# Moving the DRAM round trips of index lists and expert weights from the sync engine's queue to the scalar engine's

**Profile.** The page is one execution under the profiler, slowest core; times in us unless marked ns, Lnnn a source line. Parts: engine busy times, 40 slices in busy tenths (PEclk is TensorE's granted clock), DMA queues, the critical chain, the costliest instruction groups (busy, mean ns, idle before and its releaser), DMA issues.

```text
span 3432.6 us, 27814 instructions
## 1 busy us (share of the span) xinstructions
PE 2336.2 (68%) x9232; PEld 988.4 (29%) x9232; DVE 2001.6 (58%) x4670; ACT 561.7 (16%) x995; POOL 1969.6 (57%) x2076
## 2 busy tenths in 40 slices
PE   8998766777767766888767766888876554333334
PEld 6445432232223332243224332324222111000000
DVE  1117966654477766754457767775446888455440
ACT  1422101320011012341011011334101010000000
POOL 1002556665566556766556656666556667777775
PEclk9998887888888887999878888989898667666556
DMA  7446999999999999999999999999999999999998
GB/s 244 147 158 224 350 383 404 406 407 403 404 406 400 385 371 405 408 404 404 404 406 403 399 366 405 407 403 397 405 403 408 403 404 397 407 408 406 406 408 322
DMA packets 448751, 1294.07 MB, mean 377 GB/s; under 512 B 82064, under 2 KB 96408, under 8 KB 448480
## 3 DMA queue, kind: packets, MB, share of 16 engines
q0 software_dynamic: 295712, 1077.31, 79.4%
q1 hardware_dynamic: 152896, 214.99, 17.7%
HBM read 1274.03 MB, written 21.26 MB: 377 GB/s over the span
## 4 chain that ended last, share of the span: by engine, by line
DMA 48%; PE 21%; POOL 15%; issue 8%; DVE 7%; ACT 1%; SPq 1%; POOLq 0%; ACTq 0%; DVEq 0%
DMA v_rows<-in_peer_v,index_turned 23%; DMA u_rows<-in_peer_u,index_all 14%; POOL u_rows L874 7%; POOL v_rows L889 7%; PE sums L1236 7%; DVE u_rows L1761 3%; PE sums L944 3%; DMA idx_dram<-index_all 3%; DMA w_ring<-in_w_in 2%; PE front L985 2%; DMA wts_dram<-expert_wts 2%; DMA v_dram<-v_stage 2%; PE sums L925 2%; PE front L1061 1%; PE sums L967 1%
## 5 line engine op out<-in xcount | busy, mean ns | idle before, releaser
L1761 DVE CUSTOM_DVE_ANT_0 u_rows<-h_held,u_rows 128x1024 f32<-128x1024 f32 x1024 | 1249.2, 1221 | 854.0 <-DMA u_rows<-in_peer_u,index_all 851.5
L889 POOL DMA_INDIRECT v_rows<-in_peer_v,index_turned x1000 | 951.8, 952 | 786.8 <-PE sums L1236 529.6
L874 POOL DMA_INDIRECT u_rows<-in_peer_u,index_all x1024 | 984.9, 962 | 622.5 <-DVE index_all L1671 264.8
L1236 PE MATMUL sums<-v_rows,expert_wts_spread 128*32 128x512 f32 x4000 | 711.0, 847 | 880.1 <-DMA v_rows<-in_peer_v,index_turned 875.1
L1236 PEld LDWEIGHTS sums<-v_rows,expert_wts_spread 128*32 128x32 f32 x4000 | 130.9, 136 | 1326.2 <-DMA v_rows<-in_peer_v,index_turned 938.7
L944 PE MATMUL front<-w_ring,hT 128*128 128x512 f32 x576 | 274.7, 624 | 19.2 <-DMA w_ring<-in_w_in 19.2
L985 PE MATMUL front<-w_ring,h2T 128*128 128x512 f32 x512 | 246.9, 627 | 0.0
L1251 ACT ACT_TABLE_LOAD x91 | 116.8, 1283 | 602.0 <-DVE shifted L1653 256.6
L925 PE MATMUL front<-hT,w_ring 128*128 128x256 f32 x768 | 197.9, 410 | 24.7 <-DMA w_ring<-in_w_in 24.7
L925 PEld LDWEIGHTS front<-hT,w_ring 128*128 128x128 f32 x768 | 154.6, 207 | 87.5 <-issue 65.9
L944 PEld LDWEIGHTS front<-w_ring,hT 128*128 128x128 f32 x576 | 110.5, 200 | 183.7 <-issue 162.0
(11 more groups left out here) (148 smaller groups left out, 2216.8 us busy)
## 6 DMA issues: line engine op xcount, KB each, us to landing
w_ring<-in_w_in SPq DMA_DIRECT2D x80, 1024.0 KB, 12.2
w_ring<-in_peer_w_query SPq DMA_DIRECT2D x32, 1024.0 KB, 15.9
w_ring<-in_w_out SPq DMA_DIRECT2D x16, 1024.0 KB, 11.7
u_rows<-in_peer_u,index_all POOLq DMA_INDIRECT x1024, 11.8
v_rows<-in_peer_v,index_turned POOLq DMA_INDIRECT x1000
ca_bias<-bias_dram SPq DMA_DIRECT2D x32, 320.0 KB, 6.6
w_ring<-in_w_sb_proj SPq DMA_DIRECT2D x8, 1024.0 KB, 11.7
w_ring<-in_w_ca_proj SPq DMA_DIRECT2D x8, 1024.0 KB, 12.4
```

The lines of the kernel that those rows point to most:

```text
L874: pool.indirect_dma_start(u_rows[:, n % RU, :], None, expert_u[0], bass.IndirectOffsetOnAxis(idx[:, chunk, n % GE:n % GE + 1], 0)).then_in ...
L889: pool.indirect_dma_start(rows[:, slot, :], None, expert_v[0], bass.IndirectOffsetOnAxis(idx4[:, chunk, j, at:at + 1], 0)).then_inc(landed ...
L1236: mm = nc.tensor.matmul(sums[j * GE:(j + 1) * GE, a, :], wx[:, chunk % 2, at, j, :], rows[:, v_place(m)[1], a * HALF:(a + 1) * HALF], star ...
L1761: nc.vector.tensor_tensor_reduce(row, held_row, row, 1.0, 0.0, ALU.mult, ALU.add, dots[:, c % 2, n % GE:n % GE + 1]).then_inc(dot_set, 1)
```

**Timings so far.**

| | before |
|---|---|
| time, median of 3 | 3428.01 us |
| the profiled execution's own time | 3434.32 us |
| its span in the profile | 3432.6 us |
| TensorE matmul busy | 2336.2 us (68%) |
| VectorE busy | 2001.6 us (58%) |
| ScalarE busy | 561.7 us (16%) |
| GpSimd busy | 1969.6 us (57%) |
| moved by DMA | 1294.07 MB, 377 GB/s over the span |
| of it the software queue (gathers) | 1077.31 MB, 79.4% of 16 engines' span |
| granted TensorE clock, mean | 0.821 |

**Computes.**

```python
scores = jnp.einsum('thpc,hpnc->thpn', q, keys_f)          # q = h2 @ w_query
top_v, top_i = lax.top_k(scores, 16)                       # two halves of the key
cand_v = top_v[:, :, 0, :, None] + top_v[:, :, 1, None, :]
best_v, best_pos = lax.top_k(cand_v.reshape(...), 16)
expert_idx = jnp.take_along_axis(cand_i, best_pos, axis=-1)
g = jax.nn.softmax(best_v, axis=-1)
u = expert_u[expert_idx]                                   # 128 rows of 4 KB for each token
a = jax.nn.gelu(jnp.einsum('thkd,td->thk', u, xf), approximate=False)
vsel = expert_v[expert_idx]                                # another 128 rows of 4 KB
return jnp.einsum('thk,thkd->td', g * a, vsel)
```

**Patch.** The sync engine no longer issues the round trips. ScalarE does, in two steps. For an index list the store stands at the tick at which the sync engine had it, and the read 4 ticks later; the search of each group has 4 ticks more for this. For the expert weights the store stands at the third slot of a chunk of 32, as before, and the read at the sixth. The waits ahead of the store and of the read are the same ones, now on ScalarE. VectorE still takes the turned weights at the ninth slot.

```diff
+TURN_AFTER = 4
 def q_ticks(gi):
-    return Q_EVERY * QG * blocks(gi) + PIECE_AT
+    return Q_EVERY * QG * blocks(gi) + PIECE_AT + TURN_AFTER
 # sync engine
             def search(gi):
                 for t in range(q_ticks(gi)):
                     load_halves(gi, "search", t)
-                    for m in range(QG * nb):
-                        g, i = m // nb, m % nb
-                        if t == Q_EVERY * m + PIECE_AT + SEARCH_PIECES - 1:
-                            chunk = QG * (b0 + i) + g
-                            c = QG * b0 + m
-                            sp.wait_ge(idx_set, c + 1)
-                            sp.dma_start(idx_dram[chunk], idx[:, chunk, :]).then_inc(idx_out[c % 2], 16)
-                            sp.wait_ge(idx_out[c % 2], 16 * (c // 2 + 1))
-                            sp.dma_start(idx4[:, chunk, :, :], idx_dram[chunk].rearrange(...)).then_inc(idx4_in[c % 2], 16)
                     yield
             def slot(k):
-                if k < NSLOT + 4 and k % GE == 3 and k > GE:
-                    c = k // GE - 1
-                    sp.wait_ge(wts_set, c + 1)
-                    sp.dma_start(wts_dram[c], wts[:, c % 2, :]).then_inc(wts_out[c % 2], 16)
-                    sp.wait_ge(wts_out[c % 2], 16 * (c // 2 + 1))
-                    if c >= 2:
-                        sp.wait_ge(wx_set, c - 1)
-                    sp.dma_start(wts4[:, c % 2, :, :], wts_dram[c].rearrange(...)).then_inc(wts4_in[c % 2], 16)
 # scalar engine
+            def store_index(gi, m):
+                b, g = first_block(gi) + m % blocks(gi), m // blocks(gi)
+                c = QG * first_block(gi) + m
+                act.wait_ge(idx_set, c + 1)
+                act.dma_start(idx_dram[QG * b + g], idx[:, QG * b + g, :]).then_inc(idx_out[c % 2], 16)
+            def turn_index(gi, m):
+                chunk = QG * (first_block(gi) + m % blocks(gi)) + m // blocks(gi)
+                c = QG * first_block(gi) + m
+                act.wait_ge(idx_out[c % 2], 16 * (c // 2 + 1))
+                act.dma_start(idx4[:, chunk, :, :], idx_dram[chunk].rearrange(...)).then_inc(idx4_in[c % 2], 16)
             def search(gi):
                 ...
                         if part == PIECE_AT + 13:
                             gate_exp(gi, m)
+                        if part == PIECE_AT + SEARCH_PIECES - 1:
+                            store_index(gi, m)
+                        if part == PIECE_AT + SEARCH_PIECES - 1 + TURN_AFTER:
+                            turn_index(gi, m)
             def slot(k):
                 ...
+                if k % GE == 3 and GE < k < NSLOT + 4:
+                    c = k // GE - 1
+                    act.wait_ge(wts_set, c + 1)
+                    act.dma_start(wts_dram[c], wts[:, c % 2, :]).then_inc(wts_out[c % 2], 16)
+                if k % GE == 6 and GE < k < NSLOT + 7:
+                    c = k // GE - 1
+                    act.wait_ge(wts_out[c % 2], 16 * (c // 2 + 1))
+                    if c >= 2:
+                        act.wait_ge(wx_set, c - 1)
+                    act.dma_start(wts4[:, c % 2, :, :], wts_dram[c].rearrange(...)).then_inc(wts4_in[c % 2], 16)
```

More of the change, by code:

```diff
@@ L776, in search @@
             def search(gi):
-                b0, nb = GROUPS[gi]
                 for t in range(q_ticks(gi)):
                     load_halves(gi, "search", t)
-                    for m in range(QG * nb):
-                        g, i = m // nb, m % nb
-                        if t == Q_EVERY * m + PIECE_AT + SEARCH_PIECES - 1:
-                            chunk = QG * (b0 + i) + g
-                            c = QG * b0 + m
-                            sp.wait_ge(idx_set, c + 1)
-                            sp.dma_start(idx_dram[chunk], idx[:, chunk, :]).then_inc(idx_out[c % 2], 16)
-                            sp.wait_ge(idx_out[c % 2], 16 * (c // 2 + 1))
-                            sp.dma_start(idx4[:, chunk, :, :], idx_dram[chunk].rearrange("(j t) (r n) -> (t r) j n", j=ROWS4, r=ROWS4)).then_inc(idx4_in[c % 2], 16)
                     yield
             def slot(k):
-                if k < NSLOT + 4 and k % GE == 3 and k > GE:
-                    c = k // GE - 1
-                    sp.wait_ge(wts_set, c + 1)
-                    sp.dma_start(wts_dram[c], wts[:, c % 2, :]).then_inc(wts_out[c % 2], 16)
-                    sp.wait_ge(wts_out[c % 2], 16 * (c // 2 + 1))
-                    if c >= 2:
-                        sp.wait_ge(wx_set, c - 1)
-                    sp.dma_start(wts4[:, c % 2, :, :], wts_dram[c].rearrange("(j t) (r n) -> (t r) j n", j=ROWS4, r=ROWS4)).then_inc(wts4_in[c % 2], 16)
                 if (k - LAG) % NSEL == 4 and k - LAG >= NSEL:
@@ L1396, in gate_exp @@
                 nc.scalar.activation(shifted[:, :, :], shifted[:, :, :], ACT.Exp).then_inc(gexp_set, 1)
+            def store_index(gi, m):
[7 more added lines that the diff above has]
+                act.wait_ge(idx_out[c % 2], 16 * (c // 2 + 1))
+                act.dma_start(idx4[:, chunk, :, :], idx_dram[chunk].rearrange("(j t) (r n) -> (t r) j n", j=ROWS4, r=ROWS4)).then_inc(idx4_in[c % 2], 16)
             def heads(gi, stage, t):
@@ L1493, in slot @@
                     nc.scalar.activation(gel[:, c % 2, :], dots[:, c % 2, :], ACT.Gelu).then_inc(gel_set, 1)
+                if k % GE == 3 and GE < k < NSLOT + 4:
[7 more added lines that the diff above has]
+                        act.wait_ge(wx_set, c - 1)
+                    act.dma_start(wts4[:, c % 2, :, :], wts_dram[c].rearrange("(j t) (r n) -> (t r) j n", j=ROWS4, r=ROWS4)).then_inc(wts4_in[c % 2], 16)
                 if (k - LAG) % NSEL == 2 and k - LAG > NSEL:
```

**Forecast.** The prediction took DMA, at 406 GB/s of gathers, to bound the kernel from about 500 us on. About 60% of 20.4 us in the dips, 12 us, off 3428 gave 3416 us, range 3400 to 3435.

**Outcome.** The edit hardly moved the run time (-0.38%).

The kernel after takes 3416.26 us, the median of 6 runs (3415.63 to 3421.91); the kernel before, beside it, 3428.04 us (3426.55 to 3432.68). The ratio is 0.9962, with a 95% interval of 0.9953 to 0.9972. The two spans in the profiles, 3432.6 and 3415.2 us, lie further apart (17.4 us) than the medians (11.8 us), because the profiled execution of before ran 6.3 us above its median.

A forecast was written before the change was run, and what follows sets the result against it.

The forecast's parts named there:

- the gathers' rate bounds the kernel, and the gain is in its dips: From about 500 us on, DMA bounds the kernel at 406 GB/s; only stretches below that rate, together 20.4 us, can be won.
- The way from the queue to the gathers: Sync engine stands at stores, matmul weights, keys and values issue late, TensorE sums late, `v` places free late, gathers stop.
- the two forecast dips: 1100 to 1300 us (388 and 376 GB/s) and 2000 to 2100 us (371): missing bytes worth 4.4, 7.4 and 8.6 us.
- The last link: End of the predicted chain: TensorE sums late, places of the `v` rows come free late, and GpSimd's gathers stop.
- 60% of 20.4 us, and nothing elsewhere: Expected gain: about 12 us of the 20.4 us missing in the dips, none elsewhere, as the rate there is already full.
- ScalarE would stand some us at many of the reads: 4 ticks or 3 slots cover only part of an 8 to 11.5 us store, delaying copies out of PSUM for TensorE.
- the way to the other side: ScalarE's standing is worse: 24 index reads of groups 1 to 3 each cost 1 us more, 3452 us; slower had chance 0.15.

**Why the time came out as forecast, though several steps did not hold.**

**The main cause.** The kernel got 11.8 us faster (3428.04 to 3416.26 us, ratio 0.9962) because the turned expert weights no longer come back late to VectorE in the stretches where the gathers' rate fell. Before, the store of an index list could fall behind 3 MB of matmul weight loads on the sync engine's queue and take 27 us; the store of the expert weights was not issued before that one had landed, or fell behind the loads itself; and VectorE stood 17 to 21 us for the turned weights. While it stood it freed no `u` rows, and its late search work held up ScalarE's copies and TensorE's sums, so that places of `v` rows came free late too; the gathers, which bound the kernel at some 405 GB/s, ran dry. The change does two things to this chain: it takes the round trips to a queue without large loads, and it issues each read later than its store, so that the sync or the scalar engine can go on in between. Four kernels with the same plan of ticks and all round trips on one engine's queue tell them apart (ratio to the time before, each good to about 0.1%):

| | read at once | read behind by the lag |
|---|---|---|
| sync engine's queue | 1.0019 | 0.9980 |
| scalar engine's queue | 0.9973 | 0.9962 (the change) |

The queue alone is worth 0.46% (some 16 us), the lag alone 0.39% (some 13 us), and both together 0.57% (some 20 us): each cuts the same chain, so they don't add up. The four ticks by themselves cost 0.19%, which is why 20 us at equal ticks come out as 12. That the weights are the part that counts is shown by moving only their round trip, with its lag: 0.9972, again 16 us less than with nothing moved. Moving only the index lists, with their lag, gave 0.9959, since the weights' store then no longer waits for theirs; VectorE's longest wait for the turned weights was 8.0 us in that run.

**That the gathers' rate bounds the kernel, and the gain is in its dips: right.** The rate rose from 388 and 376 to 403 and 398 GB/s between 1100 and 1300 us, and from 371 to 401 between 2000 and 2100. By the starts of the gathers these two places gave 8.8 and 7.7 us.

**The way from the queue to the gathers: its beginning was wrong, its end partly right.** The prediction had the matmul weights, keys and values issued late behind the sync engine's waits, so that TensorE summed late and the places of the `v` rows came free late. In the two forecast dips late matmul weights were not the main cost. With all round trips on the scalar engine, and the sync engine made to wait until each index list's turned read had landed, 20 of 144 loads of matmul weights were issued 8 to 17.5 us later than in the change, and the time was 3419.79 us (0.9972 of before), 3.5 us above it. With only the weights' round trip moved, the next load of projection weights still went only after the 27 us store of the index list, at 1199.57 us, and the 16 us came back all the same. What the prediction left out is that the same queue carries the weights for which VectorE stands: that wait fell from 63.6 to 23.0 us over the span, and its longest from 20.4 to 8.0. The trace of before did show it: the chain had a weight store of 27 us, which I took for a wait of the sync engine alone, and behind it a row of VectorE standing 20.4 us for what that store carried.

The last link, TensorE's late sums, was there. In the kernel before GpSimd waited 529.6 us for them and after it 519.2 us, the longest wait down from 15.1 to 10.2 us, while its total for `u` rows that VectorE frees stayed at 106 us. In the dip after 1200 us the sums were late twice: once when TensorE had stood 9.7 us for projection weights (GpSimd then waited 10.5 us), and once behind VectorE's stand (6.9 us). How much of the 8.8 us of this dip belongs to each isn't shown.

The total of 620 us in which the sync engine stood is not a price. With the weights' trips left on it, it stood 243.1 us for their stores at the time of the change. But one kind of stand did cost: the one between the store of an index list and the store of the weights. With the lag alone, on the sync engine's queue, the turned weights were read back at 1194.93 us in place of 1209.06, and VectorE stood 10.3 us there in place of 20.8.

VectorE's wait can't be read as a price list either. In that same run it was the largest of all, 94.6 us, and the time 0.9980 of before. One stand of 18.2 us fell at about 1900 us, where the rate stayed at 381 GB/s (1905 to 1930 us); stands of 20.8 and 19.6 us with the four ticks alone had 353 and 327 GB/s around them. Why the one was cheap wasn't tried.

**60% of 20.4 us, and nothing elsewhere: luck in the sum.** The 60% had no row behind it. In the two profiles the two forecast dips gave 16.5 us, 81% and not 60%. Elsewhere there was more: 6.8 us where the search of group 0 ends, a dip from 400 to 500 us that the prediction left out (378 to 402 GB/s); the DMA engines' share is at its highest digit from the fifth of the 40 slices on, so from 343 us, and this stretch counts. And 9.5 us were given back in between, where the rate was already full (from 1300 to 1900 us it is 405 GB/s before and 402 after). Why it is a little lower there wasn't tried. All these parts are from the two profiles, which differ by 17.4 us and not by the 11.8 us between the medians, so they are too large in sum.

This first dip is the one place where the trace of before shows the predicted way from end to end. TensorE stands for projection weights, and GpSimd then for its sums:

```profile
449.73 2.90 PE L925 MATMUL front<-hT,w_ring 128*128 128x256 f32 x6 [11.36 <-DMA w_ring<-in_w_in]
```

```profile
463.40 0.94 POOL L889 DMA_INDIRECT v_rows<-in_peer_v,index_turned  x1 [15.08 <-PE sums L1236]
```

With the expert weights alone moved and no ticks both waits were still there (12.3 and 15.5 us); with the four ticks alone they were gone, but 10.4 us of waiting for sums came at 583 us and the next 100 us had 390 GB/s in place of 404. Which part of the change removes this dip is open, as the index lists were never moved without the ticks.

**That ScalarE would stand some us at many of the reads: mostly wrong.** It stood 18.2 us in all at stores of index lists, and no row names one of weights. On its own queue a store of an index list was done in about 6 us in place of 10, so 4 ticks or 3 slots cover most of them. With the lag taken away ScalarE stood 321 us and the time was 3421.66 us (0.9973): the way to the other side, by which its standing would be worse than the sync engine's was and the time 3452 us, was far off.

The Trainium skill, page "DMA: Bandwidth & Descriptors", section "Queues, rings and completion order", says that the sync and the scalar engine each own a row of rings on the same 16 DMA engines, that an engine takes the descriptors of one ring in order, and that it goes round the rows packet by packet. The runs agree: the store of 1171 us took 27.10 us (7.10 of them for its issue) behind the loads in the sync engine's row, and 6.3 us in the scalar engine's row with the same three loads under way, in the run without the lag. The same page of the Trainium skill says under "Issuing engines are not separate DMA queues" that issuing from several engines only saves issue time. For bandwidth that agrees here (the best slices of the profile's page have 408 GB/s before and 409 after); for the latency of a small transfer it doesn't, by the 21 us between 27.1 and 6.3, and the measurement decides.

**What to carry to other kernels.**

A small transfer that somebody waits for doesn't belong in the queue that carries the large loads: look in the trace for the longest issue-to-landing of the small transfers, see which megabytes lie ahead of it, and follow what it carries to the engine that stands for it. Look also at what the issuing engine holds back while it waits: here issuing the second store before waiting for the first brought 13 us without any other queue. The total of an issuing engine's waits is no price; test it by letting it wait without the transfer, and check in the trace that the wait did delay what comes behind it. When a change also shifts a plan of ticks, run the shift alone: here it cost 0.19% by itself, and without that run the gain of queue and lag (20 us at equal ticks) would have been read as 12.

**What the runs showed of the hardware that I had not expected.**

- Right behind 3 MB of loads the issue of a 16 KB store mostly took 5.3 to 8.75 us on the sync engine, where 0.34 us is usual (at three such places 2.1 to 3.5 us): the engine that issues is held up as well, before the transfer begins to wait.
- The stores of index lists were done after a median of 9.8 us (at most 20.3, issue not counted) on the shared queue, and 5.9 us (at most 7.5) on one without large loads, with the index lists alone moved, while the DMA engines were as busy. In the change itself, by the issue of the read, it was 5.9 us and at most 10.3.
- Moving 2.1 MB of 1294 MB to another queue changed the kernel's rate from 377 to 379 GB/s.
